# Mixture-of-experts tail of a two-layer decoder trunk: whole-row down matrices, both last quarts' gate and up products first, a split final norm

## The edit

The loads of down matrices bring a whole matrix each, with rows of 8 KB on a partition instead of two pieces of 4 KB in 2 KB rows; only those of the last quart (number 7) still come in halves. Both halves of gate and up of quarts 6 and 7 are issued ahead of the down matrices of the quart before. The last down matrices go to place 1, which the gate and up products of quart 6 free. On TensorE, ScalarE and VectorE the order at the end of a layer is: gate and up of quart 6, of quart 7, down of quart 6, down of quart 7. In the last of these, the left half is combined before the right half's down product. The final norm takes the sums of squares of the left halves first, and each token tile's result is made by ScalarE (left 512 columns) and VectorE (right 512 columns). Kept hidden values of quart 7 go to place 0. VectorE's and ScalarE's loops follow TensorE's.

```diff
@@ -116,6 +117,7 @@
...
         hidT = scr[:, 1280:1536].rearrange("p (c s) -> p c s", c=FC)
...
@@ -368,11 +372,17 @@
...
             def load_down(l, q, parity):
-                for n in range(2):
+                for e in range(LANES):
+                    sp.dma_start(w_dn[:, DN_AT, e].rearrange("p c n -> p (c n)"),
+                                 down_dram[l, q * LANES + e].rearrange("p c n -> p (c n)")
+                                 ).then_inc(dn_loaded[parity], 16)
+
+            def load_last_down(l, q):
+
+                for n, landed in enumerate((dn_loaded[1], dn_last)):
                     for e in range(LANES):
-                        sp.dma_start(w_dn[:, DN_AT, e, :, 512 * n:512 * n + 512],
-                                     down_dram[l, q * LANES + e, :, :, 512 * n:512 * n + 512]
-                                     ).then_inc(dn_loaded[parity][n], 16)
+                        sp.dma_start(w_dn[:, LAST_DN_AT, e, :, 512 * n:512 * n + 512],
+                                     down_dram[l, q * LANES + e, :, :, 512 * n:512 * n + 512]).then_inc(landed, 16)
...
@@ -453,11 +463,11 @@
                     before_last = jobs_before(l, q - 1)
                     sp.wait_ge(a_done[l], before_last)
                     load_gu(l, q, 0, q % 2)
+                    load_gu(l, q, 1, q % 2)
                     sp.wait_ge(b_done[l], before_last)
                     load_down(l, q - 1, 1 - q % 2)
-                    load_gu(l, q, 1, q % 2)
-                sp.wait_ge(b_done[l], jobs_before(l, QUARTS - 1))
-                load_down(l, QUARTS - 1, 1)
+                sp.wait_ge(a_done[l], jobs_before(l, QUARTS - 1))
+                load_last_down(l, QUARTS - 1)
 
             experts(0)
 
@@ -873,34 +883,66 @@
...
-            def down_combine(l, q, half, gen, job):
-
+            def down(l, at, n):
+                for c in range(FC):
+                    for e in range(LANES):
+                        m = mm(ps[4 + n][SLOTS * e:SLOTS * e + SLOTS, :], hidT[:, c, SLOTS * e:SLOTS * e + SLOTS],
+                               w_dn[:, at, e, c, 512 * n:512 * n + 512], start=(c == 0), stop=(c == FC - 1))
+                m.then_inc((b_half, b_done)[n][l], 1)
+
+            def combine(l, n):
+                for t in range(T):
+                    m = mm(ps[2 * t + n][:, :], comb[:, P * t:P * t + P], ysb[:, 512 * n:512 * n + 512],
+                           start=False, stop=False, skip_group_check=True)
+                    if n == 1:
+                        m.then_inc((comb0_done, comb_done)[t][l], 1)
+                if n == 0:
+                    m.then_inc(comb_left[l], 1)
+
...
+            def down_combine(l, half, gen, job):
                 pe.wait_ge(hidT_sb[l], job + 1)
-                for n in range(2):
-                    pe.wait_ge(dn_loaded[half][n], gen)
-                    for c in range(FC):
-                        for e in range(LANES):
-                            m = mm(ps[4 + n][SLOTS * e:SLOTS * e + SLOTS, :],
-                                   hidT[:, c, SLOTS * e:SLOTS * e + SLOTS],
-                                   w_dn[:, DN_AT, e, c, 512 * n:512 * n + 512], start=(c == 0),
-                                   stop=(c == FC - 1))
-                    m.then_inc((b_half, b_done)[n][l], 1)
-                    if n == 0:
-                        pe.wait_ge(pickg_ready[l], job + 1)
-                        for t in range(T):
-                            m = tr(ps[6][:, P * t:P * t + P], pickg[:, t].rearrange("p e s -> p (e s)"),
-                                   ident[:, :])
-                        m.then_inc(cT[l], 1)
-
+                pe.wait_ge(dn_loaded[half], gen)
+                down(l, DN_AT, 0)
+                transpose_pick(l, job)
+                down(l, DN_AT, 1)
                 pe.wait_ge(comb_sb[l], job + 1)
-                for n in range(2):
-                    pe.wait_ge((y_a, y_d)[n][l], job + 1)
-                    for t in range(T):
-                        m = mm(ps[2 * t + n][:, :], comb[:, P * t:P * t + P],
-                               ysb[:, 512 * n:512 * n + 512], start=False, stop=False,
-                               skip_group_check=True)
-                        if n == 1:
-                            m.then_inc((comb0_done, comb_done)[t][l], 1)
+                pe.wait_ge(y_a[l], job + 1)
+                combine(l, 0)
+                pe.wait_ge(y_d[l], job + 1)
+                combine(l, 1)
+
+            def down_combine_last(l, gen, job):
+
+                pe.wait_ge(hidT_sb[l], job + 1)
+                pe.wait_ge(dn_loaded[1], gen)
+                down(l, LAST_DN_AT, 0)
+                transpose_pick(l, job)
+                pe.wait_ge(comb_sb[l], job + 1)
+                pe.wait_ge(y_a[l], job + 1)
+                combine(l, 0)
+                pe.wait_ge(dn_last, 16 * 4 * (l + 1))
+                down(l, LAST_DN_AT, 1)
+                pe.wait_ge(y_d[l], job + 1)
+                combine(l, 1)
+
+            def last_quarts(l, gen):
+
+                first6, end6 = jobs_of(pe, l, LAST - 1)
+                with pe.Fori(first6, end6) as job:
+                    gather_gate_up(l, LAST - 1, 0, gen, job)
+                first7, end7 = jobs_of(pe, l, LAST)
+                with pe.Fori(first7, end7) as job:
+                    gather_gate_up(l, LAST, 1, gen, job)
+                with pe.Fori(first6, end6) as job:
+                    down_combine(l, 0, gen, job)
+                with pe.Fori(first7, end7) as job:
+                    down_combine_last(l, gen, job)
...
@@ -911,24 +953,25 @@
...
             def experts(l):
                 pe.wait_ge(hp_ready[l], 2)
                 GEN = 16 * 4
                 gen0 = GEN * (QUARTS // 2 * l + 1)
                 first_quart(l, gen0)
-                with pe.Fori(0, QUARTS // 2 - 1) as i:
+                with pe.Fori(0, QUARTS // 2 - 2) as i:
                     quart(l, 2 * i + 1, 1, gen0 + i * GEN)
                     quart(l, 2 * i + 2, 0, gen0 + GEN + i * GEN)
-                quart(l, QUARTS - 1, 1, gen0 + GEN * (QUARTS // 2 - 1))
+                quart(l, LAST - 2, 1, gen0 + GEN * (QUARTS // 2 - 2))
+                last_quarts(l, gen0 + GEN * (QUARTS // 2 - 1))
...
@@ -1124,37 +1179,37 @@
...
+                quart(l, QUARTS - 3)
+                last_quarts(l)
 
                 A(spare, ones[:, 0:1], ACT.Sqrt)
                 jobs = act.value_load(bounds[0:1, l, QUARTS:QUARTS + 1], min_val=1, max_val=8 * QUARTS)
-                act.wait_ge(comb0_done[l], jobs)
+                act.wait_ge(comb_left[l], jobs)
                 if l == LAYERS - 1:
                     final_squares(jobs)
                     return
                 for t in range(T):
-                    if t == 1:
-                        act.wait_ge(comb_done[l], jobs)
                     nc.scalar.copy(xs[:, t, 0:512], ps[2 * t][:, :]).then_inc(xr[2 * l + 2][t], 1)
+                act.wait_ge(comb_done[l], jobs)
+                nc.scalar.copy(xs[:, 1, 512:D], ps[3][:, :]).then_inc(xr[2 * l + 2][1], 1)
 
             def final_squares(jobs):
 
-                for t in range(T):
-                    if t == 1:
-                        act.wait_ge(comb_done[LAYERS - 1], jobs)
-                    for n in range(2):
+                for n in range(2):
+                    for t in range(T):
+                        if n == 1:
+                            act.wait_ge((comb0_done, comb_done)[t][LAYERS - 1], jobs)
                         A(junk_final[2 * t + n], ps[2 * t + n][:, :], ACT.Square, accum_out=ssf[:, t, n:n + 1]
                           ).then_inc(sq_done, 1)
                 for t in range(T):
                     act.wait_ge(rec_ready, 2 * 2 * LAYERS + t + 1)
                     A(rstd[:, t:t + 1], ms[:, t:t + 1], ACT.Sqrt).then_inc(rstd_ready, 1)
-                    if t == 0:
-                        act.wait_ge(gained, 2)
-                        act.wait_ge(rstd_ready, 2 * 2 * LAYERS + 1)
-                        A(xs[:, 0, :], xs[:, 0, :], ACT.Identity, scale=rstd[:, 0:1]).then_inc(y_out[0], 1)
+                    act.wait_ge(gained, t + 1)
+                    act.wait_ge(rstd_ready, 2 * 2 * LAYERS + t + 1)
+                    A(xs[:, t, 0:512], xs[:, t, 0:512], ACT.Identity, scale=rstd[:, t:t + 1]).then_inc(y_out[t], 1)
...
@@ -1479,18 +1548,36 @@
...
+                quart(l, QUARTS - 3)
+                first_pick(l, QUARTS - 2)
+                last_quarts(l)
+                if l == LAYERS - 1:
+                    final_norm_out()
+                    return
                 jobs = dve.value_load(bounds[0:1, l, QUARTS:QUARTS + 1], min_val=1, max_val=8 * QUARTS)
-                if l == LAYERS - 1:
-                    return
+                dve.wait_ge(comb0_done[l], jobs)
+                V.tensor_copy(xs[:, 0, 512:D], ps[1][:, :]).then_inc(xr[2 * l + 2][0], 1)
+
+            def final_norm_out():
+
+                dve.wait_ge(gain_loaded, 16 * 3)
```

(84 more changed lines are left out.)

## The computation

```python
def hier_moe(h, ...):                      # h: 256 tokens x 1024
    ...                                    # gates: 2 of 32 experts for each token
    def expert_step(acc, params):
        wg, wu, wd, ge = params            # 1024x256, 1024x256, 256x1024
        hh = jax.nn.silu(t @ wg) * (t @ wu)
        return acc + ge[:, None].astype(t.dtype) * (hh @ wd), None
    ...
# reference(), after both layers:
    return rms_norm(x, final_norm)
```

## The kernel as it stood

| | us |
|---|---|
| median of 3 runs | 719.39 |
| the profiled execution's own time | 718.8 |
| its span in the profile | 717.0 |
| PE busy in the span | 628.1 (88%) |
| DVE / ACT busy in the span | 198.4 (28%) / 154.0 (21%) |
| main DMA queue, share of 16 engines | 83.0% of the span |

### Its profile

How to read it: one execution, slowest core, us unless ns; L and a number is a source line. 1 busy time by engine, 2 the same in 40 slices (tenths; PEclk the granted TensorE clock), 3 DMA queues, 4 the chain that set the end, 5 groups by cost and what they waited for, 6 DMA issues and landing times.

```text
span 717.0 us, 9521 instructions
## 1 busy us (share of the span) xinstructions
PE 628.1 (88%) x3452; PEld 297.8 (42%) x3453; DVE 198.4 (28%) x736; ACT 154.0 (21%) x395; POOL 11.7 (2%) x22
## 2 busy tenths in 40 slices
PE   7999998999877958697799999999999677699685
PEld 3444565463432414333335566464244133144141
DVE  2312366172201111021124565171221111112113
ACT  2010366232000000000023586143100000001003
POOL 3000000000000000000000200000000000000000
PEclk9999999999979989899899999999999898899899
DMA  9887555346999999999999636550999999999993
GB/s 310 286 335 285 202 217 217 136 195 226 403 413 399 422 401 414 406 403 410 406 390 421 265 129 212 226 229 5 335 397 421 400 412 410 403 406 415 400 403 136
DMA packets 72238, 231.28 MB, mean 323 GB/s; under 512 B 11408, under 2 KB 11408, under 8 KB 57616
## 3 DMA queue, kind: packets, MB, share of 16 engines
q1 hardware_dynamic: 71392, 230.78, 83.0%
q10 hardware_dynamic: 816, 0.11, 0.1%
HBM read 229.82 MB, written 1.05 MB: 322 GB/s over the span
## 4 chain that ended last, share of the span: by engine, by line
PE 55%; SPq 22%; DMA 16%; DVE 3%; ACT 2%; issue 2%; ACTq 0%; DVEq 0%
SPq L373 21%; DMA weights<-in_moe_w_down 11%; PE ps L587 10%; PE ps L863 8%; PE ps L685 8%; PE ps L883 6%; DMA weights<-in_moe_w_up 5%; PE ps L849 3%; PE ps L899 3%; PE ps L634 2%; PE ps L607 2%; PE ps L772 2%; PE ps L564 1%; PE ps L633 1%; PE ps L650 1%
## 5 line engine op out<-in xcount | busy, mean ns | idle before, releaser
L883 PE MATMUL ps<-weights,scr 128*32 128x512 f32 x544 | 81.6, 727 | 66.8 <-DMA weights<-in_moe_w_down 63.9
L863 PE MATMUL ps<-weights,scr 128*32 128x512 f32 x1088 | 120.3, 594 | 3.2 <-DMA weights<-in_moe_w_up 3.2
L587 PE MATMUL ps<-weights,hT 128*128 128x512 f32 x160 | 72.3, 609 | 0.8 <-DVE hT L1210 0.8
L849 PEld LDWEIGHTS ps<-scr,vh 128*128 128x128 f32 x544 | 63.4, 192 | 8.1 <-issue 7.5
L863 PEld LDWEIGHTS ps<-weights,scr 128*32 128x32 f32 x1088 | 33.9, 110 | 76.4 <-issue 74.9
L899 PE MATMUL ps<-scr 128*128 128x512 f32 x136 | 63.7, 611 | 0.0
L849 PE MATMUL ps<-scr,vh 128*128 128x128 f32 x544 | 63.5, 275 | 0.0
L883 PEld LDWEIGHTS ps<-weights,scr 128*32 128x32 f32 x544 | 15.9, 122 | 111.8 <-DMA weights<-in_moe_w_down 74.4
L685 PE MATMUL ps<-weights,hT 128*128 128x512 f32 x128 | 59.4, 595 | 0.0
L587 PEld LDWEIGHTS ps<-weights,hT 128*128 128x128 f32 x160 | 30.8, 196 | 37.6 <-issue 36.1
L899 PEld LDWEIGHTS ps<-scr 128*128 128x128 f32 x136 | 24.8, 192 | 39.9 <-issue 39.9
(11 more groups left out here) (216 smaller groups left out, 599.0 us busy)
## 6 DMA issues: line engine op xcount, KB each, us to landing
weights<-in_moe_w_down SPq DMA_DIRECT2D x128, 512.0 KB, 12.0
weights<-in_moe_w_gate SPq DMA_DIRECT2D x56, 1024.0 KB, 14.9
weights<-in_moe_w_up SPq DMA_DIRECT2D x56, 1024.0 KB, 16.7
weights<-in_ev_w_in SPq DMA_DIRECT2D x5, 2048.0 KB, 9.2
weights<-in_moe_w_gate SPq DMA_DIRECT2D x16, 512.0 KB, 10.4
weights<-in_moe_w_up SPq DMA_DIRECT2D x16, 512.0 KB, 11.2
weights<-in_ev_w_out SPq DMA_DIRECT2D x2, 2048.0 KB, 8.2
weights<-in_od_w_out SPq DMA_DIRECT2D x2, 2048.0 KB, 11.7
```

What stands on the lines that cost most here:

```text
L587: m = mm(ps[4 + i % 4][:, :], hT[:, c, P * t:P * t + P], w[n % 2][:, c, :], start=(c == 0), stop=(c == C - 1), skip_group_check=True)
L849: m = mm(ps[4 + c // 4][:, P * (c % 4):P * (c % 4) + P], hp[:, t, P * c:P * c + P], pick[:, t].rearrange("p e s -> p (e s)"), start=(t == ...
L863: m = mm(ps[6][SLOTS * e:SLOTS * e + SLOTS, :], xgT[:, c, SLOTS * e:SLOTS * e + SLOTS], w_gu[:, GU_AT[half][e // 2], e % 2, :, c, :], star ...
L883: m = mm(ps[4 + n][SLOTS * e:SLOTS * e + SLOTS, :], hidT[:, c, SLOTS * e:SLOTS * e + SLOTS], w_dn[:, DN_AT, e, c, 512 * n:512 * n + 512], ...
```

## Expected

Loads were taken to bound the middle quarts, and TensorE's own work each layer's end after down of quart 5 lands. Two layers' +0.3 us each and the norm's -0.8 gave 719.2 us, range 716.0 to 721.8.

## On the chip

About level: a run takes 0.27% more time than it did.

The changed kernel takes 721.74 us (median of 12 runs, 720.99 to 722.92) against 719.67 us before (12 runs in the same comparison): ratio 1.0027, 95% interval 1.002 to 1.0035. It is a little slower. The two profiled executions lie further apart than the medians: 722.92 us after, the slowest of its twelve, and 718.8 before.

A forecast was written before the change was run, and what follows sets the result against it.

The forecast's parts named there:

- the difference of the two sums: End of each layer's experts: 83 us after down 4 landed, less 3.5, against 79.1 before, so 0.3 us later.
- the gain of the loads that had added up: Loads up to down of quart 4: four quarts at 0.9 us less each, 3.5 us earlier in each layer.
- the stretch from down of quart 4 to the last combine: End of each layer: 29.8 us until down 5 lands, then 53 us of TensorE work, 83 us in all.
- The pace of the middle quarts: Middle quarts, paced by loads: down matrices in 8 KB rows take 9.95 us, 0.9 us less per quart.
- TensorE's work behind down of quart 5: After down 5 lands: down 5 9.7, gate and up 26.7, down 6 7.6, down 7 9.2, total 53 us.
- The landing of down of quart 5: End of each layer: down 5 lands 29.8 us behind down 4 (19.9 + 9.9), with TensorE starved until then.
- The norm: Final norm, 4.1 us before from the last combine: left half's work done earlier gains 0.8 us.
- The split combine: Last quart of each layer: down 7 with its split combine takes 9.2 us of TensorE's 53 us.
- One reading: Kernel before, layer 1: last down product began at 701.95 just as its data came, loads and TensorE level.
- The rival named: Slower side: 2 KB rows cost nothing, middle wins nothing, both tails lose 3.8 us, 726 us; slower by over 0.2%: 0.22.
- The sum: Whole kernel: +0.3 +0.3 -0.8, so 719.2 us; within 0.2% given 0.43.

## Afterwards

### Why the prediction's sum came out 2.5 us too low

**Main cause.** The loss comes from one load's place. The second half of quart 6's gate and up matrices now goes out ahead of the down matrices of quart 5, so those land about 10 us later (an estimate: 4.19 MB at 422 GB/s). TensorE stands idle for 6.6 to 7.6 us until they come, and then has 53 to 54 us of work left in each layer. With that one load moved back and all the rest of the change kept, the kernel took 709.9 us, against 721.7 with the change and 719.8 before. The faster rows pay back part of this, and the split combine of the last quart adds to it.

**What was right.** The prediction said that TensorE would be starved until down of quart 5 lands and wait for no load after it, and that the longer tail would eat up the faster loads. The traces show both. It took the place of the load as given and did not ask what it costs.

**The step that failed** is the difference of the two sums that left each layer's experts 0.3 us later. Measured in the profiled executions it is 0.8 us in layer 0 and 3.0 in layer 1. Two terms were mis-sized: the gain of the loads that had added up was too high (3.5 us, measured 2.9 and 2.8), and the stretch from down of quart 4 to the last combine too low (83 us, measured 82.9 and 85.0; before it was 79.2).

**The pace of the middle quarts** was forecast to rise by 0.9 us per quart, since 8 KB rows would move as fast as those of gate and up. Measured: from 30.75 to 29.8 us. The halves that end a quart's wait came every 30.7 us before, so the gain is 0.8 to 0.9 us. Four down matrices went from 10.8 to 9.9 us, that is from 388 to 422 GB/s. The Trainium skill, page "DMA: Bandwidth & Descriptors", section "Specifications", has 512 B as the least size for line rate; here 2 KB rows stayed 8% under 8 KB ones, and the measurement decides. The size of a load changed with the rows, from 512 KB to 1024 KB. The kernel before has both kinds of row in loads of 512 KB: gate and up matrices with 4 KB rows moved at 404 to 420 GB/s (514 to 526 us of its trace), and the down matrices behind them with 2 KB rows at 385 to 387 (526 to 534 us). So the rows matter at one size of load; which load moves when is worked out there from the bytes.

**How much of it had added up** by down of quart 4: the prediction counted four quarts, 3.5 us. The traces show 2.9 us in layer 0 (296.81 to 294.63, with 0.69 us added by which this execution was already late at 31 us, ahead of anything that changed) and 2.8 in layer 1. In layer 0 each of the three quarts after quart 1 gained 0.8 us. Down of quart 1 came only 0.4 us earlier (second half at 204.79 before, whole at 205.11 after, less the same 0.69).

**TensorE's work behind down of quart 5** was forecast at 53 us: down 5 9.7, gate and up of quarts 6 and 7 26.7, down 6 7.6, down 7 with its split combine 9.2. Measured: 53.0 in layer 0 (9.0, 26.9, 7.7, 9.4) and 54.1 in layer 1 (10.0, 26.9, 7.7, 9.5). The parts behind down 5 were together 0.5 to 0.6 us above their terms in both layers. The match in layer 0 is partly chance: the clock was back at full 2.8 us after down 5 began, which made up for them, in layer 1 only after 5.1 us. The 9.7 us came from a row of the kernel before, where TensorE paused for 1.15 us between the two halves and the second ran at full clock in 1.92 us. With whole matrices there is no pause, and in layer 1 the second product began at the half clock and took 2.35 us. In the kernel with the last quart's combine unsplit, down 5 took 10.1 and 10.2 us in the two layers, so the longer figure is the commoner one.

**The landing of down of quart 5** was forecast 29.8 us behind that of quart 4. It was 29.9 us in layer 0 and 30.9 in the profiled layer 1; with the combine unsplit it was 29.9 and 30.0. The late landing of 1.1 us may thus belong to this one execution, the slowest of the twelve; its cause stays open.

**The norm** was given 0.8 us. From the last combine to the last output it took 4.13 us before and 3.47 after, 0.7 gained, for the reason given: ScalarE's squares, roots and scalings still run in a row, behind its table load. The left halves were combined at 709.6 us and their squares began at 713.0.

**The split combine** was in the sum (9.2 us; measured 9.44, against 7.77 unsplit), but its worth wasn't questioned. With it undone alone the kernel took 718.2 us, so it costs 3.5 us of the 721.7: it was built for a last right half that lands late, and that half had landed before TensorE came to it.

**One reading** of the kernel before was loose. The last quart's down products, at 701.95 us, were taken to begin just as their data came. The row names ScalarE as what released them; the last load that TensorE waited for was gate and up of quart 7, at 692.15. The sum does not use it.

**The rival named** for the slower side, rows that bring nothing and 726 us, did not come about: with the rows alone in the old order the kernel took 715.8 us, 4 less than before. But in the new order they are worth little or nothing (722.35 us with halves, 721.74 with rows, intervals that overlap). There TensorE is starved for down 5 and could begin a left half 5 us ahead of the right one; the whole-row form gives that up, and starts the left product, at the half clock, only when everything has landed. This account of the difference rests on the timelines. With halves 720.0 us had been forecast, 2.3 less than measured; in layer 1 the second half's product ran at the half clock too, which explains about 2 of it (51.4 us from there to the last combine, against 49.4 in layer 0).

**The sum** came to 719.2 us with a likeliest outcome of no change; measured 721.7, slower by 0.27%. The two profiled executions are 4.2 us apart in span: 0.7 ahead of the experts, 0.8 and 3.0 at the two layers' ends, 0.7 back in the norm, 0.4 behind the last output. The medians are only 2.1 apart, so the stages' figures show where the time went and do not add up to the medians' difference. Counted in both layers, the rows' gain was 1.3 us too high; the rest of the miss in layer 1 is the late landing of down 5, the clock at its products and the parts behind it that were taken too short. How much of this the median execution has is not shown.

### What to carry to other kernels

In a stage that loads pace, look up what each engine has left to do when each transfer lands, and order the last transfers so that the engine is not starved just before its longest run of work; a product that can go on an early landing should have its data sent first, even if the total of bytes is the same (11.9 us here). Behind the last landing that the engine waits for, faster loads bring nothing and every microsecond of its own work counts, so a split made to meet late data turns into pure cost (3.5 us here). A forecast that comes down to a difference of two sums near 80 us needs a range for that difference, and a look for the one term whose order can be swapped.

### What the runs showed of the hardware that was not expected

TensorE's granted clock was 0.50 (1.2 GHz) whenever it restarted after waiting 5 us or more for down matrices (up to 10 us in these traces), and 1.00 (2.4 GHz) later: the first product then took 3.3 to 3.6 us in place of 1.92. How long it stayed low varied. In the changed kernel's layer 0 it was back 2.8 us after the restart at 324.53, in layer 1 5.1 us after that at 660.16:

```profile
664.00:665.00 1.00, 1.00 (x6) 0.22 (x9) 0.42 (x1) 0.44 (x1) 0.00 (x0) 0.50 0.95 385
665.00:666.00 1.00, 1.00 (x12) 0.28 (x8) 0.00 (x0) 0.00 (x0) 0.00 (x0) 0.87 1.03 434
```

These are its stages of 1 us, with the clock third from the end; 0.87 is 0.26 us at 0.50 and the rest at 1.00. In the changed kernel with its down matrices in halves again, which arrive 5.2 us apart, it stayed at 0.50 for 9 us (657.25 to 666), and TensorE had paused for 0.92 us between them. The pause alone does not keep it low: in the kernel before TensorE paused for 1.15 us between the halves at 594.44 and 599.85, and the second ran at full clock. What decides it is not shown. The Trainium skill, page "TensorE: Matmul & The Clock Gate", section "What's actually happening", states that there are just these two levels; by that rule, the trace agrees: away from a change every stage of 1 us shows 0.50 or 1.00.
